# The first norm row on the sync queue between the tiles of x, and the mixer parameters issued behind the second weight slot

## The diff under test

The first layer's mixing gain row is issued by SyncE between the two tiles of x, on a semaphore of its own, in place of being GpSimd's first instruction. The fourth slot no longer waits for the parameters. GpSimd waits until slot 1 (the second) has landed before it issues the seven parameter transfers and the router's. The counts of the other gain rows are lowered by one.

```diff
@@ send
-                if j == SPLIT:
-
-                    sp.wait_ge(s["param_loaded"], 7 * LANDING)
                 if last_there(j) is not None:
                     sp.wait_ge(s["slot_split"], last_there(j) + 1)
                 sp.dma_start(to(j), src).then_inc(landed[raw_place(j)], LANDING)
 
-            for t in range(TILES):
-                sp.dma_start(xr[:, t, :], x[t * P:(t + 1) * P, :]).then_inc(s[f"x{t}_loaded"], LANDING)
+            sp.dma_start(xr[:, 0, :], x[0:P, :]).then_inc(s["x0_loaded"], LANDING)
+            sp.dma_start(gain[:, :], g_mix[0].partition_broadcast(P)).then_inc(s["first_gain_loaded"], LANDING)
+            sp.dma_start(xr[:, 1, :], x[P:2 * P, :]).then_inc(s["x1_loaded"], LANDING)
@@ gpsimd
-            load_gain(0)
             nc.gpsimd.memset(halves, -0.5).then_inc(s["const_made"], 1)
...
             nc.gpsimd.memset(ones[:, :], 1.0).then_inc(s["const_made"], 1)
+            pool.wait_ge(landed[raw_place(1)], LANDING)
             load_params(0)
             pool.dma_start(wr[:, :], w_router).then_inc(s["router_loaded"], LANDING)
@@ weighed_rows
-                dve.wait_ge(s["gain_loaded"], LANDING * (3 * l + 1))
+                if l == 0:
+                    dve.wait_ge(s["first_gain_loaded"], LANDING)
+                else:
+                    dve.wait_ge(s["gain_loaded"], LANDING * (3 * l))
@@ norm_groups
-                    dve.wait_ge(s["gain_loaded"], LANDING * (3 * l + 2))
+                    dve.wait_ge(s["gain_loaded"], LANDING * (3 * l + 1))
@@ the feed-forward norm
-                    dve.wait_ge(s["gain_loaded"], LANDING * (3 * l + 3))
+                    dve.wait_ge(s["gain_loaded"], LANDING * (3 * l + 2))
```

More of the change, by code:

```diff
@@ L277, in hybrid_trunk @@
         sems("high_ready", "slot_split", "slot_used", "tile0_done")
-        sems("x0_loaded", "x1_loaded", "gain_loaded", "param_loaded", "router_loaded")
+        sems("x0_loaded", "x1_loaded", "first_gain_loaded", "gain_loaded", "param_loaded", "router_loaded")
         sems("const_made", "const_chain", "dist_made", "masked", "ident_r_made", "router_high", "router_split", "qkg_scaled")
```

## The program it belongs to

```python
for l in range(DEPTH):                       # DEPTH = 2
    h = rms_norm(x, g_mix[l])                # x: 256 x 1024
    proj = jnp.matmul(h, w_in[l])            # 1024 x 2304
    ...                                      # mixer_a, mixer_b, mixer_c on parts of proj
    x = x + jnp.matmul(mix, w_out[l])
    h = rms_norm(x, g_ffn[l])
    if l % 2 == 0:
        x = x + swiglu(h, w_gate_d[i], w_up_d[i], w_down_d[i])
    else:
        x = x + moe(h, w_router[i], w_gate_e[i], w_up_e[i], w_down_e[i])
```

## The kernel as it stood

| What | Value |
|---|---|
| runs | 1512.31, 1513.58, 1519.47 us; median 1513.58 us |
| profiled execution | span 1508.6 us; its own time isn't listed apart from its span |
| mean granted TensorE clock | 0.983 |
| TensorE busy | 1438.2 us, 95% of the span |
| VectorE busy | 1143.0 us, 76% |
| ScalarE busy | 938.6 us, 62% |
| GpSimd busy | 79.8 us, 5% |
| moved by DMA | 423.49 MB, 281 GB/s |

### Its profile

The page is one execution under the profiler, slowest core; times in us unless marked ns, Lnnn a source line. Parts: engine busy times, 40 slices in busy tenths (PEclk is TensorE's granted clock), DMA queues, the critical chain, the costliest instruction groups (busy, mean ns, idle before and its releaser), DMA issues.

```text
span 1508.6 us, 20438 instructions
## 1 busy us (share of the span) xinstructions
PE 1438.2 (95%) x7586; PEld 1215.2 (81%) x7586; DVE 1143.0 (76%) x932; ACT 938.6 (62%) x839; POOL 79.8 (5%) x138
## 2 busy tenths in 40 slices
PE   5989999989998999999999999999999999998998
PEld 5979999979896887888788788778878878886886
DVE  4775544465766888888888798888888888886887
ACT  4464434344635776677677767767767766774774
POOL 3121000000105300000000000000000000000000
PEclk9999999999988999999999999999999999998999
DMA  9716555555135898999899899899989988998792
GB/s 330 248 46 222 195 173 189 172 169 175 57 137 179 318 366 318 342 363 366 331 326 366 325 332 368 309 386 328 366 332 324 367 316 328 364 363 307 268 367 90
DMA packets 204253, 423.49 MB, mean 281 GB/s; under 512 B 6816, under 2 KB 55968, under 8 KB 203952
## 3 DMA queue, kind: packets, MB, share of 16 engines
q1 hardware_dynamic: 202480, 416.31, 76.9%
q0 software_dynamic: 1728, 6.60, 1.2%
HBM read 421.84 MB, written 1.05 MB: 280 GB/s over the span
## 4 chain that ended last, share of the span: by engine, by line
PE 86%; DVE 6%; ACT 4%; issue 3%; DMA 0%; DVEq 0%; ACTq 0%; POOLq 0%
PE ps L1289 27%; PE ps L1291 26%; PE ps L1290 26%; DVE low L1209 2%; ACT high L775 1%; PE ps L1577 1%; PE ps L1543 1%; DVE xr L1239 1%; ACT work L585 1%; PE ps L1299 1%; DVE low L838 0%; DMA gain<-in_g_mix 0%; PE ps L1371 0%; PE ps L1358 0%; PE ps L1350 0%
## 5 line engine op out<-in xcount | busy, mean ns | idle before, releaser
L1209 DVE TENSOR_TENSOR low<-raw,high 128x2048 fp32r<-128x2048 f32 x313 | 715.4, 2291 | 135.8 <-ACT high L775 135.2
L775 ACT ACTIVATE high<-raw 128x2048 fp32r<-128x2048 f32 x313 | 599.9, 1919 | 279.5 <-PE ps L1291 279.5
L1289 PE MATMUL ps<-high,item_h 128*128 128x512 f32 x904 | 363.7, 402 | 8.8 <-issue 6.6
L1291 PE MATMUL ps<-high,item_l 128*128 128x512 f32 x904 | 357.6, 396 | 0.0
L1290 PE MATMUL ps<-low,item_h 128*128 128x512 f32 x904 | 357.5, 395 | 0.0
L838 DVE TENSOR_TENSOR low<-raw,high 128x2048 fp32r<-128x2048 f32 x66 | 150.9, 2291 | 113.7 <-ACT high L541 113.7
L1289 PE MATMUL ps<-high,part_h 128*128 128x512 f32 x528 | 211.2, 400 | 13.3 <-DVE part_l L1224 12.5
L1289 PEld LDWEIGHTS ps<-high,item_h 128*128 128x128 f32 x904 | 170.7, 189 | 51.4 <-issue 12.0
L1290 PE MATMUL ps<-low,part_h 128*128 128x512 f32 x528 | 209.8, 397 | 0.0
L1291 PE MATMUL ps<-high,part_l 128*128 128x512 f32 x528 | 209.6, 397 | 0.0
L541 ACT ACTIVATE high<-raw 128x2048 fp32r<-128x2048 f32 x66 | 126.1, 1913 | 130.7 <-PE ps L1291 125.3
(11 more groups left out here) (208 smaller groups left out, 1412.7 us busy)
## 6 DMA issues: line engine op xcount, KB each, us to landing
raw<-in_w_down_e SPq DMA_DIRECT2D x112, 1024.0 KB, 5.0
raw<-in_w_gate_e SPq DMA_DIRECT2D x104, 1024.0 KB, 5.1
raw<-in_w_up_e SPq DMA_DIRECT2D x104, 1024.0 KB, 5.2
raw<-in_w_in SPq DMA_DIRECT2D x18, 1024.0 KB, 7.8
raw<-in_w_gate_d SPq DMA_DIRECT2D x11, 1024.0 KB, 5.4
raw<-in_w_up_d SPq DMA_DIRECT2D x11, 1024.0 KB, 5.3
raw<-in_w_down_d SPq DMA_DIRECT2D x11, 1024.0 KB, 4.8
raw<-in_w_out SPq DMA_DIRECT2D x8, 1024.0 KB, 8.4
```

The lines of the kernel that those rows point to most:

```text
L775: nc.scalar.activation(high[:, split_place(j), :], raw_at(j), ACT.Copy)\
L1209: nc.vector.tensor_tensor(low[:, split_place(j), :], raw_at(j), high[:, split_place(j), :].bitcast(F32), ALU.subtract)\
L1289: nc.tensor.matmul(out_, xh, wh, start=start, stop=False)
L1291: return nc.tensor.matmul(out_, xl, wh, start=False, stop=stop)
```

## On the chip

Run time went down by 0.51%.

| What | before | after |
|---|---|---|
| median of 8 runs | 1516.07 us | 1509.57 us |
| lowest to highest | 1511.22 to 1519.47 us | 1500.71 to 1513.81 us |
| ratio, 95% interval | | 0.9949 [0.9926, 0.9972] |
| span of the profiled execution (its time) | 1508.6 us | 1511.3 us (1513.10 us) |
| TensorE busy | 1438.2 us | 1443.2 us |

The kernel is faster by 0.51%, with an interval from 0.28 to 0.74%. Yet the one profiled execution of after has the longer span, 2.7 us more.

What follows compares the result with a forecast made beforehand. The prediction took the start to be bound by a string of transfers and everything behind it by TensorE. Starting TensorE at about 15.4 us in place of 21.1 us saves 5.7 us, giving 1508.0 us, range 1504.5 to 1512.5 us.

Steps and rivals of the forecast that it cites:

- the first weight slot: Start of the kernel: TensorE idles until this slot lands and its split begins at 16.77 us; 1.7 MB of parameters precede it.
- the norm row's landing: Start of the kernel: the first norm row should land near 5.5 us, so the turning of both tiles ends near 11 us.
- TensorE's start: After the turning and the split of slot 0: TensorE should start at about 15.4 us in place of 21.1 us.
- The slots: First weight transfers: at about 3.2 us per MB, slot 0 at about 9.5 us and slot 1 at 12.5 us.
- a busy TensorE and a full ring: Behind 21.11 us: TensorE is nearly always busy and the slot ring full, so an earlier start should last to the end.
- Late parameters: Mixer parameters should land near 26 us, close to where needed; TensorE has two slots in hand, so nothing was counted.
- the first row scales: GpSimd should make them near 20 us, only after issuing the parameters; nothing was counted for it.
- one sum: Whole change at the kernel's start: 5.7 us less.
- The feared slower end: From 12.5 us parameters compete with slots, late GpSimd work stalls TensorE beyond the gain: 1522 us; slower by over 0.5%: 0.04.

## Looking back

### Why the prediction was right in its cause and too large in its size

- **Main cause.** The forecast said that the start waits for the first weight slot, which stands behind 1.7 MB of mixer parameters. That is the main cause of the measured gain. With the parameters issued late, the hold on the fourth slot gone and the norm row left on GpSimd, the first weight product came at 17.87 us in place of 21.11 us (3.24 us) and the ratio was 0.9975 [0.9953, 0.9998]. With nothing but the hold released it came at 20.78 us and the ratio was 1.0009 [0.9990, 1.0027], so 2.9 us of the 3.24 us belong to the parameters' place. With the parameters late, the hold gone and the row on the sync queue as well it came at 16.35 us, a further 1.52 us.
- **The mis-sized term.** The forecast put the norm row's landing near 5.5 us and TensorE's start at 15.4 us, for 5.7 us saved. Measured were 6.46 us and 16.35 us, for 4.76 us. The row's landing is the term that cost it: it came 0.96 us late, and the start 0.95 us. Between the two stand ScalarE's part of the turning (5.7 us from the row's landing to its end) and the split of slot 0 (4.3 us from its begin to the first product), and both took what they had taken before.
- **The slots, mis-sized too, but without a price.** Slot 0 was forecast near 9.5 us and slot 1 at 12.5 us; they landed at 11.0 and 14.3 us. The forecast used the rate of later slots, 3.2 us for each MB, for x, the row and slot 0, and these 2.5 MB took 10.3 us from the first issue at 0.71 us. Nothing waited for slot 0 any longer, but by only 1.0 us: ScalarE was free for it at 12.03 us. That this error cost nothing is in part luck.
- **Kept to the end of the dense part.** The forecast said that a busy TensorE and a full ring keep the lead. It was 4.60 us at 83 and at 107 us and 4.55 us at 327 us, read from GpSimd's row scales and its issue of the feed-forward norm row in both traces. TensorE wasn't busy all the way, though: from 75 to 113 us it worked for 30.68 of 38.00 us, and the lead held over this stretch as well.
- **Late parameters cost nothing.** The forecast put them near 26 us, and the first row scales near 20 us. The parameters were there at 25.2 us, and the first scale at 21.8 us. ScalarE did wait 2.86 us for that scale, but the next split then still waited 1.72 us for TensorE, so nothing was lost. What the forecast didn't say is that this slack rests on the fourth slot's release: with the hold kept, in one run, TensorE idled 4.51 us near 41 to 46 us, and GpSimd's group of row scales over 8 columns started at 89.18 us, against 82.72 us in the changed kernel and 87.32 us before.
- **The row's share.** The forecast counted one sum and didn't split it. The parts don't add up: the row moved alone brought no gain (1.0020 [1.0002, 1.0038]), and the first product came at 22.16 us in place of 21.11 us, since slot 0 landed at 17.83 us in place of 16.77 us. GpSimd then issued the parameters 1.3 us earlier and SyncE slot 0 0.5 us later; which of the two delayed it isn't shown.
- **The total.** 1509.57 us was measured for 1508.0 us. That they lie so close is partly luck: the forecast took 5.6 us off 1513.58 us, the median of three runs, and that of all eight runs of before is 1516.07 us. The ratio 0.9949 is 7.7 us of 1516 us, more than the 4.8 us that the traces show. A second measurement of the changed kernel gave 0.9963, 5.6 us; 4.8 us is inside both intervals. The rest fits TensorE's clock, by an estimate from the times and clocks of the runs. Over 54 later runs of the kernel before, on two chips, a run lasts about 7.7 us longer for each 0.01 of mean granted clock that it lacks, with 1.4 us of scatter left. Read against that line, the changed kernel is 5.0 us (standard error 0.9 us) and 4.4 us (0.5 us) ahead of before at equal clock in its two measurements; its first eight runs had a mean clock of 0.983, and the 54 of before 0.980. Single executions differ by more than the gain in the same way: the profiled execution of after, 4.6 us ahead at 327 us, ended its last add 2.6 us behind that of before, because six stretches of 3.41 us at half clock fell into its expert part and not two. The feared slower end, at 1522 us, didn't come.

### What to carry to other kernels

Order the first transfers by when each is needed, not by which engine has time to issue them: 1.7 MB of parameters that could land at 25 us without a loss cost some 3 us of start, because they were in flight ahead of the first weights. Look at the parts together, since here two of them alone gained nothing, and leaving either of these two out of the change cost part or all of its gain. When a change is worth a few microseconds of 1500, read it from marks in the trace that lie before the first change of the clock, as the totals scatter by more.

### What the runs showed of the hardware

- The same 512 KB norm row took 6.59 to 6.80 us from issue to landing on GpSimd's queue (6.80 and 6.59 us with the parameters in flight behind it, 6.75 us without), and 5.20 to 5.33 us on the sync queue, where it stood between the tiles of x. The Trainium skill, "DMA: Bandwidth & Descriptors", Issuing engine by pattern, says that the hardware path of the sync queue is generally the faster one; these traces agree, though the row's place among the other transfers differs too.
- TensorE's first weight products behind its idle time followed each other at 0.21 us, and from then on at 0.12 us, after 3.2 us in the trace of before, 3.4 us in that of after and 4.3 us with the parameters late and the row as before. The table of windows shows a granted clock of 1.00 there, where the trace holds no clock record yet, so for that stretch the durations say more than the table. The longer slow stretch also fits the lead that this last kernel lost: it fell from 3.24 us at the start to 2.77 us at the 8-column scales, and half of the 1.1 us is 0.55 us.
- Short stretches of half clock come in the expert part in some executions and not in others, between two and six in seven traces, at the same load; each costs about 1.7 us.
